# Retention's k and v exchange their homes and their order beside an SSD scan

## The edit

v moves from 104K to 62K, k from 62K to 104K. q, projected and rotated after v before, now comes right behind z; k follows it, both beside the SSD; v takes k's place in the source behind the SSD. The weight loads are reordered to match.

```diff
-    v_tm = V(104 * K, NTT * 512, BF16).rearrange("p (n f) -> p n f", n=NTT)
+    v_tm = V(62 * K, NTT * 512, BF16).rearrange("p (n f) -> p n f", n=NTT)
     qT = V(116 * K, 4 * NT, BF16).rearrange("p (h t) -> p h t", h=4)
-    kT = V(62 * K, 3 * 2048, BF16).rearrange("p (c h t) -> p c h t", c=3, h=4)
+    kT = V(104 * K, 3 * 2048, BF16).rearrange("p (c h t) -> p c h t", c=3, h=4)
...
-    wv_ = w_slot(w_in_d, 1024)
+    wq = w_slot(w_in_d, 0)
     wm32, wm36 = mod_load(32), mod_load(36)
-    for t in [8, 9, 10, 11] + list(range(8)):
-        b = nb()
-        tm_proj(wv_, t, b)
-        act(v_tm[:, t, :], PS(b), AF.Copy)
     mod_slot(wm32, 32)
     mod_slot(wm36, 36)
...
-    wq = w_slot(w_in_d, 0)
+    for ck in (2, 0, 1):
+        for j in range(4):
+            rope_proj(wq, j, ck, qT[:, j, ck * 512:(ck + 1) * 512])
+    wk = w_slot(w_in_d, 512)
     wm16, wm20 = mod_load(16), mod_load(20)
     for ck in (2, 0, 1):
         for j in range(4):
-            rope_proj(wq, j, ck, qT[:, j, ck * 512:(ck + 1) * 512])
+            rope_proj(wk, j, ck, kT[:, ck, j, :])
     mod_slot(wm16, 16)
     mod_slot(wm20, 20)
-    wk = w_slot(w_in_d, 512)
+    wv_ = w_slot(w_in_d, 1024)
     wg = w_slot(w_in_d, 1536)
...
     bset[0] = [0, 1, 2, 3]
-    for j in range(4):
-        rope_proj(wk, j, 2, kT[:, 2, j, :])
-    for ck in (0, 1):
-        for j in range(4):
-            rope_proj(wk, j, ck, kT[:, ck, j, :])
+    for t in [8, 9, 10, 11] + list(range(8)):
+        b = nb()
+        tm_proj(wv_, t, b)
+        act(v_tm[:, t, :], PS(b), AF.Copy)
```

## The computation

```python
h = x * (1 + sc1) + sh1
proj = h @ p['w_in']
q, k, v, g, z, xbc, dt_raw = jnp.split(proj, IN_SPLITS, axis=-1)
# retention: 4 heads of 128
if rope is not None:                       # latent tokens only
    q = apply_rope(q, rope[0], rope[1])
    k = apply_rope(k, rope[0], rope[1])
o_ret, sr_f, sr_b = bidir_scan(q, k, v, v, lg_f, lg_b, s_ret0[0], s_ret0[1])
o_ret = jax.nn.silu(g) * rms_norm(o_ret)
# SSD: 8 heads of 64
xs, bm, cm = jnp.split(jax.nn.silu(depthwise_conv(xbc, ...)), ...)
y, ss_f, ss_b = bidir_scan(cm, bm, xs * dt_f, xs * dt_b, la_f, la_b, ...)
o_ssd = rms_norm((y + d_skip * xs) * jax.nn.silu(z)) * ssd_norm_w
mix = jnp.concatenate([o_ret, o_ssd], axis=-1) @ p['w_out']
x = layer_norm(ALPHA * x + g1 * mix, ...)
ffn = (jax.nn.silu(h2 @ w_gate) * (h2 @ w_up)) @ w_down
x = layer_norm(ALPHA * x + g2 * ffn, ...)
```

## Baseline

| | before |
|---|---|
| time, median of 2 runs | 758.09 us (757.92 to 758.25) |
| time of the profiled execution | 756.41 us |
| its span, slowest core | 755.4 us (cores: 748.5 to 755.4) |
| TensorE busy | 698.8 us, 93% |
| VectorE busy | 365.1 us, 48% |
| ScalarE busy | 329.3 us, 44% |
| GpSimd busy | 258.3 us, 34% |

### One profiled run, no edit

One profiled execution on the slowest core, in us unless ns is written; L12 is line 12 of the kernel. 1 busy time (PEld: TensorE's weight loads), 2 busy tenths in 40 slices (PEclk: granted clock), 3 DMA queues, 4 the chain that ended last, 5 costly groups with the idle time before them and its releaser, 6 DMA issues.

```text
span 755.4 us, 13080 instructions; the slowest of 8 cores (748.5 to 755.4 us)
## 1 busy us (share of the span) xinstructions
PE 698.8 (93%) x4406; PEld 367.8 (49%) x4406; DVE 365.1 (48%) x747; ACT 329.3 (44%) x626; POOL 258.3 (34%) x243
## 2 busy tenths in 40 slices
PE   0689999999999997997989999999999999999995
PEld 0556455655565553555544544444444444444442
DVE  1337216344689989477676312112112211078766
ACT  1238449669776465968486211111111110032211
POOL 4011230077464868867949920200000000000000
PEclk9989899899999999998999999999999999999998
DMA  7999932129383094993004982784443230232121
GB/s 156 150 256 136 171 64 27 31 49 135 70 111 60 1 168 116 268 175 113 1 30 58 157 120 24 94 107 56 56 56 56 46 53 14 50 118 112 56 84 56
DMA packets 62321, 69.21 MB, mean 92 GB/s; under 512 B 6160, under 2 KB 51888, under 8 KB 62256
## 3 DMA queue, kind: packets, MB, share of 16 engines
q0 software_dynamic: 46752, 38.36, 37.7%
q1 hardware_dynamic: 15504, 30.01, 12.5%
HBM read 98.32 MB, written 8.40 MB: 141 GB/s over the span
## 4 chain that ended last, share of the span: by engine, by line
PE 82%; DMA 7%; ACT 4%; issue 4%; DVE 3%; POOL 0%; ACTq 0%; DVEq 0%; SPq 0%; POOLq 0%
PE psum L440 80%; DMA arena<-w_in 4%; ACT arena L454 4%; PE psum L507 2%; DMA arena<-x 1%; DMA oret<-arena 1%; DVE arena L474 1%; ACT L454 1%; DVE arena L481 1%; DVE arena L486 1%; POOL arena L501 0%; DVE arena L491 0%; POOL arena L474 0%; DVE psum L474 0%; ACTq L329 0%
## 5 line engine op out<-in xcount | busy, mean ns | idle before, releaser
L440 PE MATMUL psum<-arena 128*128 128x512 bf16 (+7 forms) x4200 | 668.8, 317 | 39.6 <-DMA arena<-w_ada 22.6
L440 PEld LDWEIGHTS psum<-arena 128*128 128x128 bf16 (+2 forms) x4200 | 338.8, 100 | 363.3 <-issue 65.9
L454 ACT ACTIVATE arena<-psum 128x512 bf16<-128x512 f32 (+2 forms) x228 | 128.5, 588 | 236.1 <-PE psum L440 222.5
L474 POOL TENSOR_TENSOR arena<-arena 128x512 bf16<-128x512 bf16 (+3 forms) x154 | 199.2, 1316 | 91.4 <-ACT arena L454 37.9
L454 ACT ACTIVATE arena<-arena 128x512 bf16<-128x512 f32 (+7 forms) x256 | 133.5, 545 | 138.8 <-DVE arena L486 69.0
L474 DVE TENSOR_TENSOR arena<-arena,psum 128x512 bf16<-128x512 bf16 (+3 forms) x115 | 83.8, 737 | 219.2 <-PE psum L440 201.0
L474 DVE TENSOR_TENSOR arena<-psum,arena 128x512 f32<-128x512 f32 (+3 forms) x116 | 71.9, 632 | 35.3 <-PE psum L440 30.8
L454 ACT ACT_TABLE_LOAD x34 | 43.6, 1283 | 26.5 <-PE psum L440 17.1
L474 DVE TENSOR_TENSOR psum<-psum,arena 128x512 f32<-128x512 f32 x56 | 37.3, 694 | 27.6 <-PE psum L440 21.2
L507 PE MATMUL psum<-arena 128*128 128x128 f32 (+2 forms) x206 | 37.2, 328 | 8.0 <-ACT arena L454 3.6
L454 ACT ACTIVATE arena<-psum,arena 128x512 bf16<-128x512 f32 (+1 forms) x48 | 33.4, 707 | 21.1 <-PE psum L440 17.6
(11 more groups left out here) (19 smaller groups left out, 67.8 us busy)
## 6 DMA issues: line engine op xcount, KB each, us to landing
arena<-w_ada POOLq DMA_DIRECT2D x12, 1024.0 KB, 19.3
arena<-x SPq DMA_DIRECT2D x6, 1024.0 KB, 15.1
arena<-w_in POOLq DMA_DIRECT2D x6, 1024.0 KB, 13.9
arena<-x SPq DMA_DIRECT2D x12, 512.0 KB, 6.4
arena<-w_gate POOLq DMA_DIRECT2D x11, 512.0 KB, 8.1
arena<-w_up POOLq DMA_DIRECT2D x11, 512.0 KB, 9.3
y<-arena SPq DMA_DIRECT2D x11, 512.0 KB, 2.6
arena<-w_down POOLq DMA_DIRECT2D x5, 1024.0 KB, 9.8
```

What stands on the lines that cost most here:

```text
L440: return P.op(PE, lambda e: e.matmul(out, lhsT=lhsT, rhs=rhs, start=start, stop=stop), [lhsT, rhs], [out], c)
L454: return P.op(ACT, lambda e: e.activation(out=out, in_=in_, func=func, **kw), [in_] + [v_ for v_ in (bias, scale) if isap(v_)], [out] + ([ ...
L474: return P.op(veng(eng), lambda e: e.tensor_tensor(out=out, in0=in0, in1=in1, op=op), [in0, in1], [out], vcost(eng, out, [in0, in1]))
```

## A guess before measuring

It took TensorE to bound the kernel almost throughout, with matmuls unchanged. Gaining 5 to 6 us (most of 4.9 us idle, some 1 us clock) against some 1 us for the earlier rotary, it predicted 753 us, range 744 to 762.

## Measured

Slower: a run takes 2.6% more time than it did.

| | before | after |
|---|---|---|
| time, median | 757.81 us (10 runs) | 776.8 us (11 runs) |
| ratio to before | | 1.0261, 95% interval 1.0231 to 1.029 |
| time of the profiled execution | 756.41 us | 772.92 us |
| its span, slowest core (all cores) | 755.4 us (748.5 to 755.4) | 771.9 us (762.2 to 771.9) |

What follows compares the result with a forecast made beforehand.

Steps and rivals of the forecast that it cites:

- The way to the other side: Beside the SSD: VectorE's fixed order puts rotary products ahead of SSD work, holding it up 16.5 us; about 774 us; slower 0.06.
- 22.6 us of free VectorE time: From 160 to 220 us: room for q's rotary and k's where q was, at some 1 us cost.
- the gaps after 340 us: After 340 us: the forecast said these gaps stay; it gave no size.
- The expected gain: 280 to 300 us: most of 4.9 us idle TensorE time goes, some 1 us for the lower clock: 5 to 6 us.
- The sizes: 280 to 300 us: 16.5 us of VectorE rotary (products 0.69 us each) leaves, 7.1 us of ScalarE copies comes in.
- TensorE's idle time there: 280 to 300 us: TensorE worked 15.08 of 20 us, VectorE 18.83; most of the 4.9 us idle should go.
- The finer release of v's memory: End of the SSD: v of block t needs only x of block t dead, a k chunk four blocks; no size.

Runs made afterwards that it cites:

- the kernel with both mends: Changed kernel with the two modulation groups behind q's tiles and a buffer of its own for the latent backward state: 760.66 us, ratio 1.0056 to the kernel before.

## Afterwards

### Why the prediction was wrong

The forecast was 753 us, a small gain, with a range of 744 to 762 us; the kernel takes 776.8 us, 2.6% more than before. The way to the other side that the forecast named, VectorE's rotary work falling where VectorE is full and holding up the SSD by 16.5 us, at 774 us, is close to what came, and it was given 0.06. Its kind was right; that its number was so near is partly luck, as the SSD ended 8.0 us later in the mean of the cores and not 16.5, and the rest came from elsewhere.

**The main cause: q was held behind two modulation groups, and so the rotary missed VectorE's free room.** The forecast counted 22.6 us of free VectorE time from 160 to 220 us and put q there at a cost of 1 us. This is the step that failed. The room was there, but q could not reach it. The projections beside the SSD share three banks of PSUM, the memory that matmuls write to, in source order. With v gone, two modulation groups stood directly ahead of q and kept two banks until their weights landed, at 185 and 192 us. VectorE was busy for 22.3 of the 40 us from 160 to 200 us, against 22.0 before: nothing of the added work was done there. It fell behind 200 us, where VectorE then was busy for 38.9 of 40 us and TensorE idled: between 200 us and the SSD's end there were now sixteen rotary tiles of 2.06 us each and not eleven, and the SSD ended 8.0 us later in the mean of the cores. With only these groups moved behind q, the rotary tiles of q and k still beside the SSD, the kernel took 767.85 us, 1.2% over the kernel before instead of 2.6%: about 10.8 of the 19.8 us by the ratios, 9 us by the medians. Six rotary tiles then ran ahead of 200 us, ten behind it, and the SSD ended as early as before (279.7 against 280.7 us on core 0). The two groups put ahead of v in the kernel before left TensorE's work only 0.7 us behind at 242 us, but their weights landed 16 to 20 us earlier there, so that run does not show what as long a hold would cost v.

**The second cause: the gaps after 340 us did not stay.** The forecast said that they would. The load of the latent backward state waits for the store of the last context state, because both use one buffer. With k rotated earlier, the space of the rotary tables and scratch came free earlier, loads of x were issued earlier, and they and weight loads of GpSimd's ran beside that store and that load, which had the DMA engines to themselves before. In the mean of the cores the store took 9.9 us to land instead of 2.5, the load 8.6 instead of 2.7. With the late SSD ahead of it, the first update of the latent state came 22.4 us late, and TensorE was busy for 11.9 instead of 16.1 us from 340 to 360 us on core 0. That the other transfers lengthened these two was read from the order of issue and the landing times, and not tried alone. That this stretch of the chain cost time was tried: with a buffer of its own for the latent state, on top of the moved groups, the kernel took 760.66 us, 0.56% over the kernel before, which is another 4.8 us by the ratios; in the kernel before the same buffer gained nothing (758.9 us, 0.35% more). That buffer takes the load out of the crowd and out of SyncE's queue as well as from behind the store, so it shows what the stretch costs and not which part of it.

**The rest, about 4.2 us, is not settled.** In the kernel with both mends TensorE idled 6.6 us from 180 to 220 us, 4.4 us of it ended by VectorE products, where the kernel before idled 0.7 us. This would fit with v as the better filler, as its tiles need no VectorE. No run tested it by itself, and differences of half a per cent also arise from reordering alone.

**The expected gain did not come.** The sizes were right: a rotary product takes 0.69 us after as before, and VectorE's load from 280 to 300 us fell from 19.15 to 10.5 us. But the forecast took TensorE's idle time there for VectorE's doing, and the waits of the kernel before, on core 0 from 280 to 300 us (total, times, longest), say otherwise; the GpSimd and ScalarE instructions that ended them belong to the SSD's last block and to the retention, and only 0.3 us was ended by a rotary product:

```profile
PE psum L440 <- POOL arena L474: 2.4, 2, 2.0
PE psum L440 <- ACT arena L454: 1.8, 2, 0.9
PE psum L440 <- DVE arena L474: 0.3, 1, 0.3
```

After, TensorE idled 4.7 us there, as before, and its granted clock was 0.85 instead of 0.91: the SSD's last block ended 9.2 us later (289.9 against 280.7 us on core 0), and TensorE waited mostly (3.2 us) for the state updates at the retention's start, one of them held by the store of the context state. The finer release of v's memory, block by block, brought nothing: v's weights had been issued at 195 us, but the first v tile ran at 260 us, when the SSD's last block left the fourth bank, and the first v tiles of the other three banks waited for k's last tile and for two further modulation groups, which stand ahead of v in the rotation.

Two statements of the Trainium skill bear on this. The Trainium skill's page "Perfetto Trace Analysis", section "Optimization Strategy", says that the same gap repeating on the engine that should be saturated can mean that SBUF or PSUM lacks room for the next tile. This trace agrees in part: with the two banks freed, VectorE's work from 160 to 200 us rose from 22.3 to 29.4 us, while TensorE's idle time from 160 to 240 us fell only from 9.6 to 6.6 us. The Trainium skill's page "DMA: Bandwidth & Descriptors", section "Queues, rings and completion order", says that a DMA engine takes turns between the queues it has work for, packet by packet. The trace fits with that in part: from 301 to 318 us after, packets of GpSimd's queue took 52.5% of the engines' time beside 54.2% of SyncE's, where from 289 to 296 us before SyncE's queue was alone. The rule does not bear on the loads of x, which are on the same queue as the stores.

### What to carry to other kernels

Room on an engine is usable only if the work can reach it: before moving work into a gap, follow what stands ahead of it in the shared rotation of buffers, and for which load that waits. Before counting an idle stretch as a gain, read which instruction ends its waits; that another engine is busy there does not make it the cause. Beside a stage that fills VectorE, a filler that is evicted by ScalarE is likely to be worth more than one that needs VectorE; this case suggests it and does not show it. Memory that comes free earlier starts transfers earlier; look at which small store or load on the path they then crowd, and whether it needs to share a buffer at all.

### What the runs showed of the hardware

On core 0 a 256 KB state store took between 2.3 and 6.3 us to land in the kernel before and between 5.6 and 13.8 us in the changed one, where other loads ran beside it. A product of 64 partitions by 512 from PSUM took as long on VectorE as one of 128 by 512, 0.688 against 0.685 us. And taking the rotary of k away from the kernel before, 16.5 us of VectorE work, made it 0.57% slower: in a kernel with one fixed order per engine, less work in one place isn't by itself less time.
